# Order of the value products and the transpositions of the probabilities on TensorE at odd attention steps

### What is the reference?

```python
def attend(q, k, v, scale):
    s = jnp.einsum('bqhd,bkhd->bhqk', q, k).astype(jnp.float32) * scale
    p = jax.nn.softmax(s, axis=-1).astype(v.dtype)
    return jnp.einsum('bhqk,bkhd->bqhd', p, v)
...
    ya_x = blocked_attention(qa_x, jnp.concatenate([ka_c, ka_x], axis=1),
                             jnp.concatenate([va_c, va_x], axis=1), MLA_SCALE).reshape(B, S, MLA_WIDTH)
...
    yb_x = neighborhood_attention(qb_x, kb_x, vb_x, kb_c, vb_c, na_rpb, rows).reshape(B, S, NA_WIDTH)
```

### What does the change do?

The two blocks of the step that follow the scores become functions, `turn_probabilities` (the transpositions) and `weigh_values` (the value products), with their text unchanged. At even steps they run in the order of before. At odd steps `weigh_values` runs first. The other engines' programs are unchanged.

```diff
+        def turn_probabilities(eng, l, s):
+
+            c0, n = ATT_C0[l], n_chunks(l)
+            if 2 <= s < n + 2:
+                c = s - 2
+                keys = chunk_info(l, c)[4]
+                eng.wait_ge(a_exp, c0 + c + 1)
+                for a, b in keys:
+                    part = a // SEQ
+                    if part == 0:
+                        wait_if(eng, a_latent_lo, latent_parts(l, c))
+                    else:
+                        wait_if(eng, a_ptl, c0 + c)
+                    for k in range(a // P, b // P):
+                        last = eng.transpose(pmid[:, k * P:(k + 1) * P], prob[:, c % 3, k * P:(k + 1) * P], ident[:, :])
+                    last.then_inc((a_latent_t, a_t)[part], 1)
+
+        def weigh_values(eng, l, s):
+
+            c0 = ATT_C0[l]
+            if s >= 4:
+                b, part = (s - 4) // 2, s % 2
+                kind, i, j, q0, keys = chunk_info(l, 2 * b)
+                tiles = [[k for k in range(TOK // P) if k >= SEQ // P or 0 <= k - near(kind, x)[0] < near(kind, x)[1]]
+                         for x in (q0, q0 + P)]
+                kc = sorted(set(tiles[0] + tiles[1]), key=lambda k: (k >= SEQ // P, not all(k in t for t in tiles), k))
+                if part == 0:
+                    eng.wait_ge(a_ptl, c0 + 2 * b + 2)
+                    wait_if(eng, a_out, c0 // 2 + b - 1)
+                    eng.wait_ge(a_rsum, c0 + 2 * b + 2)
+                    for h in range(2):
+                        at = (b % 2) * 512 + (2 + h) * P
+                        eng.transpose(psum2[:, at:at + P], stat[:, (2 * b + h) % STATS, 2:3].broadcast_to([P, P]),
+                                      ident[:, :])
+                vals = v_both[:, :, 2 * i + j, :] if kind == "mla" else vn_both[i][:, :, j, :]
+                both = psum2[:, (b % 2) * 512:(b % 2) * 512 + 2 * P].rearrange("p (c q) -> p c q", c=2)
+                for k in kc[:len(kc) // 2] if part == 0 else kc[len(kc) // 2:]:
+                    c1, c2 = [h for h in range(2) if k in tiles[h]][0], [h for h in range(2) if k in tiles[h]][-1] + 1
+                    dst, slots = both[:, c1:c2, :], slice(2 * (b % 2) + c1, 2 * (b % 2) + c2)
+                    ph, pl = pt_hi[:, k, slots, :], pt_lo[:, k, slots, :]
+                    first, end = k == kc[0], k == kc[-1]
+                    if first:
+                        eng.matmul(dst, vals[:, k, :], ph, start=True, stop=False)
+                    last = eng.matmul(dst[0:V_DIM], vals[:, k, 0:V_DIM], pl, start=False, stop=False)
+                    if not first:
+                        last = eng.matmul(dst, vals[:, k, :], ph, start=False, stop=end)
+                if part:
+                    last.then_inc(a_pv, 1)
...
                    last.then_inc(a_s, 1)
-                if 2 <= s < n + 2:
-                    c = s - 2
...
-                            last = eng.transpose(pmid[:, k * P:(k + 1) * P], prob[:, c % 3, k * P:(k + 1) * P], ident[:, :])
-                        last.then_inc((a_latent_t, a_t)[part], 1)
-                if s >= 4:
...
-                    if part:
-                        last.then_inc(a_pv, 1)
+                if s % 2:
+                    weigh_values(eng, l, s)
+                    turn_probabilities(eng, l, s)
+                else:
+                    turn_probabilities(eng, l, s)
+                    weigh_values(eng, l, s)
```

### Where does the old version spend its time?

One profiled execution on the slowest core, in us unless ns is written; L12 is line 12 of the kernel. 1 busy time (PEld: TensorE's weight loads), 2 busy tenths in 40 slices (PEclk: granted clock), 3 DMA queues, 4 the chain that ended last, 5 costly groups with the idle time before them and its releaser, 6 DMA issues.

```text
span 2887.6 us, 42480 instructions
## 1 busy us (share of the span) xinstructions
PE 2807.2 (97%) x16327; PEld 2646.7 (92%) x16327; DVE 1482.7 (51%) x2293; ACT 947.4 (33%) x1526; POOL 263.3 (9%) x279
## 2 busy tenths in 40 slices
PE   7999999999988899999999999999999998999999
PEld 5999999989977789999999999999998987888887
DVE  6554355455477665533553555245346587633332
ACT  3221122233388642211222322112224388532231
POOL 1000000031234210000000100000003234000000
PEclk9999999999999999999999999999999999999999
DMA  6433243223100224322442234133223201233333
GB/s 224 135 122 99 82 137 122 82 63 78 32 14 12 79 74 134 124 85 81 137 133 58 88 117 134 55 123 117 72 65 87 58 14 46 81 95 107 90 100 90
DMA packets 361092, 262.99 MB, mean 91 GB/s; under 512 B 11086, under 2 KB 339188, under 8 KB 359952
## 3 DMA queue, kind: packets, MB, share of 16 engines
q1 hardware_dynamic: 359440, 256.86, 29.5%
q10 hardware_dynamic: 896, 4.46, 0.4%
q0 software_dynamic: 640, 0.09, 0.0%
HBM read 255.08 MB, written 2.10 MB: 89 GB/s over the span
## 4 chain that ended last, share of the span: by engine, by line
PE 89%; ACT 4%; DVE 3%; issue 2%; POOL 1%; DMA 0%; SPq 0%; POOLq 0%; ACTq 0%; DVEq 0%
PE pair L427 24%; PE pair L428 24%; PE pair L435 24%; PE pair L1311 2%; PE pair L1313 2%; PE pair L1312 2%; PE pair L682 2%; PE pmid L2109 2%; PE pair L683 2%; PE pair L684 2%; ACT prob L2180 1%; ACT pt_hi L2165 1%; DVE pt_lo L2254 1%; PE psum L2134 1%; PE psum L2136 1%
## 5 line engine op out<-in xcount | busy, mean ns | idle before, releaser
L427 PE MATMUL pair<-h_lo,w_hi 128*128 128x384 f32 (+1 forms) x2656 | 906.4, 343 | 0.7 <-ACT sg L1102 0.4
L428 PE MATMUL pair<-h_hi,w_hi 128*128 128x384 f32 (+1 forms) x2656 | 905.4, 343 | 0.0
L427 PEld LDWEIGHTS pair<-h_lo,w_hi 128*128 128x128 f32 x2656 | 498.5, 188 | 22.8 <-issue 0.6
L428 PEld LDWEIGHTS pair<-h_hi,w_hi 128*128 128x128 f32 x2656 | 498.8, 188 | 21.3
L403 DVE TENSOR_TENSOR w_lo<-w_raw,w_hi 128x1024 fp32r<-128x1024 f32 (+1 forms) x262 | 349.0, 1332 | 324.5 <-ACT w_hi L396 321.3
L435 PE MATMUL pair<-h_hi,w_lo 128*128 128x384 f32 (+1 forms) x2656 | 513.8, 343 | 0.0
L435 PEld LDWEIGHTS pair<-h_hi,w_lo 128*128 128x128 f32 x2656 | 463.4, 188 | 20.6
L396 ACT ACTIVATE w_hi<-w_raw 128x1024 fp32r<-128x1024 f32 (+1 forms) x262 | 296.2, 1131 | 539.8 <-PE pair L435 507.4
L427 PE MATMUL pair<-s_lo,w_hi 128*128 128x384 f32 (+1 forms) x1100 | 377.7, 343 | 0.0
L428 PE MATMUL pair<-s_hi,w_hi 128*128 128x384 f32 (+1 forms) x1100 | 377.2, 343 | 0.0
L949 DVE SCALAR_TENSOR_TENSOR pmid<-mod_raw,cs_rows 128x1024 f32<-128x1024 f32 x256 | 315.3, 1232 | 74.8 <-DMA mod_raw<-in_w_mod_rows 58.1
(11 more groups left out here) (310 smaller groups left out, 3603.3 us busy)
## 6 DMA issues: line engine op xcount, KB each, us to landing
mod_raw<-in_w_mod_rows SPq DMA_DIRECT2D x64, 1024.0 KB, 4.9
w_raw<-in_w_ffn_gate SPq DMA_DIRECT2D x88, 512.0 KB, 3.8
w_raw<-in_w_ffn_up SPq DMA_DIRECT2D x88, 512.0 KB, 3.8
w_raw<-in_w_ffn_down SPq DMA_DIRECT2D x64, 704.0 KB, 4.6
w_raw<-in_w_in SPq DMA_DIRECT2D x32, 512.0 KB, 4.0
w_raw<-in_w_out SPq DMA_DIRECT2D x12, 512.0 KB, 4.2
w_raw<-in_w_q_up SPq DMA_DIRECT2D x8, 576.0 KB, 4.1
mod_first<-in_w_mod ACTq DMA_DIRECT2D x4, 1024.0 KB, 9.2
```

The costliest lines, as they stand in the source:

```text
L427: eng.matmul(dst, wh, rl, start=k == 0, stop=False)
L428: eng.matmul(dst, wh, rh, start=False, stop=False)
```

### What were the times without the change?

| What | Value |
|---|---|
| Time, median of 3 runs | 2892.13 us (2889.28 to 2896.05) |
| The profiled execution: time, span | 2889.44 us, 2887.6 us |
| TensorE matmul busy | 2807.2 us (97%) |
| VectorE, ScalarE, GpSimd busy | 1482.7 us (51%), 947.4 us (33%), 263.3 us (9%) |
| Chain that ended last: TensorE's share | 89% |
| First layer's attention, 870 to 925 us: TensorE, VectorE, ScalarE busy | 46.96, 43.20, 46.18 of 55.00 us |
| Second layer's attention, 2390 to 2430 us: the same | 36.12, 32.63, 34.62 of 40.00 us |
| Granted TensorE clock, whole span | 0.996 |

### Faster or slower?

The kernel needs nearly the same time, 0.3% more.

The changed kernel takes 2901.27 us (median of 9 runs, 2898.26 to 2903.18) against 2892.13 us (9 runs of the kernel before, 2889.06 to 2896.05): a ratio of 1.003 with a 95% interval of 1.0022 to 1.0038, so about 9 us slower. The two profiled executions lie on opposite sides of their medians (2889.44 and 2902.55 us), so their spans differ by more, 13.1 us. In the traces the first layer's attention grows from 173.97 to 176.58 us (+2.6), the second layer's from 133.79 to 142.07 us (+8.3), and all the rest by about 2 us, which I put down to the choice of the two executions.

A forecast was written before the change was run, and what follows sets the result against it. The `pmid` loop through TensorE, ScalarE and VectorE, or TensorE's own work, was taken to set each step's pace; 5 us in the second layer plus 2 in the first gave 7 us, 2899 us, 8 in 10 between 2886 and 2911.

The forecast's parts named there:

- The main cause: Attention steps: the `pmid` loop through TensorE, ScalarE and VectorE, no link of which the change shortens; 20.8 us of first-layer waits.
- The two intervals of a pair: Second layer: odd to even transpositions falls from 2.44 to about 2.2 us; even to odd rises from 2.97 to 3.42.
- about 0.2: Second layer: growth in us of a pair of steps where TensorE sets the pace, from 0.24 gained and 0.45 added.
- The 24 pairs of the second layer, 5 us: Second layer's attention: 24 pairs of steps, each about 0.2 us longer, give 5 us.
- The first layer, 2 us: First layer's attention, 36 pairs: many steps go by the loop and stay; short context steps let 2 us be added.
- The way to a faster kernel: First layer: nearly half of 20.8 us waits filled at odd steps, not returning: 2883 us; faster by over 0.2%: 0.17.

### Why was the prediction right in direction and short by two microseconds?

The forecast was 2899 us, 7 us slower; measured were 2901.27, 9.1 us slower.

**The main cause was named and holds.** In each step TensorE transposes probabilities into one PSUM buffer, ScalarE rounds them out of it and VectorE takes the remainder; only then may TensorE transpose again. The change leaves only the scores between an odd step's transpositions and the next even one's, less work than this loop takes, so the value products that filled a gap at the odd step open another at the even step. In the first layer TensorE's wait for the remainder fell from 9.0 to 5.7 us at odd steps and rose from 11.9 to 21.7 at even ones. In the second layer's latent attention a pair of steps grew from 5.23 to 5.52 us. With VectorE's part taken out of the loop (the remainder left out of the result), so that the buffer came free sooner, the same pair took 5.05 us in the old order and 5.10 in the new: five sixths of the difference were gone. With the new order in these steps alone the kernel was 4.4 us slower (2.0 to 7.5).

**The two intervals of a pair.** Forecast from odd to even transpositions: about 2.2 us; measured 2.17. The terms given for it, the start of the subtraction and two thirds of its length, add up to 2.04; the rest stood there without a source, and the trace bears it out. From even to odd: 3.42; measured 3.36. The failing step is the sum made of them. It took the even-to-odd interval of before as 2.97 us, from one pair in which the transpositions had waited. Over thirteen pairs of before seven of these intervals were about 2.67 us and six 2.94, 2.79 in the mean, so a pair grew by 0.29 us, not by "about 0.2".

**The 24 pairs of the second layer, 5 us.** The forecast put 0.2 us on each pair of steps. In the traces this layer's attention grew by 8.3: 3.8 in thirteen latent pairs and 4.5 behind them. The step applied the loop to all 24 pairs; for the neighbourhood heads that leaves out the larger cost. There a second mechanism acts: later transpositions at odd steps delay ScalarE's copy, and behind it in ScalarE's queue stands the rounding of the next head's queries, which passes through GpSimd and a DMA to that head's first scores. For every other head the values, rounded a step after the queries, come last. TensorE's four waits for the first scores of a new head grew by 3.1 us in all. With the new order in the latent attention alone, only the wait at the first neighbourhood head grew (1.63 to 2.18 us); with the new order in the neighbourhood attention alone, only the other three did (1.47, 3.56, 1.51 to 2.02, 4.37, 2.56). The chain through ScalarE's queue is read from the trace, 0.69 us later at the rounding and 0.72 us later at the next head; a kernel with the rounding ahead of the copy was not tried. With the new order in the neighbourhood attention alone the kernel was 2 us slower, with an interval that holds zero.

TensorE also spent more time at half clock in these heads. That this comes from the order is not shown: with the new order in the latent attention alone, the third and fourth neighbourhood heads were 1.2 and 1.1 us longer at a lower clock, though their order and their waits were those of before.

**The first layer, 2 us.** The trace has 2.6, the times leave about 2.8 (9.14 less the 4.36 and 1.95 of the second layer's two parts alone, each uncertain by 2 to 3 us). The forecast had put 2 us there without a sum, so that it came near is luck as much as insight. That many steps there go by the loop and stay as they are holds: four heads of its latent attention, twelve pairs of steps, took 59.05 us before and 59.40 after. Without VectorE in the loop the new order still cost 1.85 us in this layer, 1.4 of them in scores that wait for the exponentials; this wait was 1.2 us both in the kernel before and in the changed one. So that experiment does not say how much of the 2.6 us is the loop.

**The way to a faster kernel** asked that nearly half of the first layer's waits for the subtraction fall at odd steps, be filled, and not come back at the even ones. The first part was so: 9.0 of the 20.8 us stood at odd steps. But 3.3 us of them were filled, and 9.7 us came up at the even steps, so that this wait went to 27.4 us in all, against 3.4 us saved on the wait for the exponentials.

### What carries over to other kernels?

Where one buffer passes through several engines, work moved into the gap on one side of a loop is taken out of the other side: write down both intervals between successive uses, each as the larger of TensorE's work and the loop, and take them from an average of pairs, not from one. Then follow what the other engines' queues hold behind the work that moved: here a copy that waited longer held up the preparation of the next head, which nothing in the diff touches.

### What did the runs show of the hardware?

An elementwise subtraction on VectorE was slower with both operands in SBUF than with one in PSUM, but only while GpSimd worked. In the kernel whose subtraction reads `pt_hi` twice, 512 columns took 1.05 us in the mean, against 0.69 us with one operand in PSUM. That mean hides two cases. The operations of GpSimd and VectorE in that kernel, two chunks (start, us, engine, line, operation):

```profile
2379.46 1.83 POOL L2206 TENSOR_TENSOR ks_lo<-k_f,ks_hi 96x768 fp32r<-96x768 f32 x1 [3.19 <-ACT ks_hi L2143]
2380.11 3.15 DVE L2254 TENSOR_TENSOR pt_lo<-pt_hi 128x512 fp32r<-128x512 f32 x2
2381.61 1.37 POOL L2220 TENSOR_TENSOR h_lo<-y_f,h_hi 128x512 fp32r<-128x512 f32 x1 [0.32 <-ACT h_hi L2057]
2384.12 1.01 DVE L2254 TENSOR_TENSOR pt_lo<-pt_hi 128x512 fp32r<-128x512 f32 x2
```

With GpSimd idle a chunk's two subtractions took 1.01 us; while GpSimd worked, 3.15. The time grew with the overlap: 1.23 us where GpSimd worked for 0.35 us of it, 1.74 for 0.85, 3.29 for 2.99. In the kernel before, with one operand in PSUM, they took 1.01 to 1.02 us with GpSimd busy or not. The Trainium skill says in "GPSIMD Engine Reference", section "1. Specifications", that GpSimd shares its SBUF interfaces with VectorE and contends with its instructions that have two SBUF inputs; these rows agree.

TensorE's granted clock fell behind a wait of 2.07 us at a new head (0.65 over the next 4 us), while behind a wait of 2.23 us in the same kernel it stayed at 1.00. At the fourth neighbourhood head it stayed at 1.00 behind a wait of 1.51 us in the kernel before, and fell behind one of 1.47 us, to 0.57 over the next 4 us, in the kernel with the new order in the latent attention alone. The length of one wait alone did not tell.
